# Bias read back behind the inverse's blocks, written earlier; opening by column halves, factor of o and last turn of k moved

## The diff under test

GpSimd sends `bias_rows` out before the load of `levels`, no longer between two scalings of the inverse's stage, and reads `bias_g` back after the 16 transfers of `Db` and `DTb`, no longer ahead of the inverse. The opening is cut by column halves: ScalarE scales the first half of the second token tile, VectorE the second half, TensorE turns the first four column tiles before it waits for the others, and the first half of the first chunk is split in two pieces. Block 3 of the stage `kt` goes from its slot to the next, ahead of `vt`. `output_sums` moves three slots earlier, `output_factor` one. The last quarter of the output is stored in two pieces.

```diff
@@ def slot_stages(n, half):
-    return [STAGE_AT[where]] if where in STAGE_AT else []
+    if where not in STAGE_AT:
+        return []
+    name = STAGE_AT[where]
+    if name == "kt":
+        return [("kt", range(NB - 1))]
+    return ([("kt", (NB - 1,))] if name == "vt" else []) + [(name, range(NB))]
...
+OUT_PIECES = [(0, slice(0, 512)), (0, slice(512, 1024)), (1, slice(0, 512)), (1, slice(512, 768)), (1, slice(768, 1024))]
@@ gpsimd
                 nc.gpsimd.tensor_tensor(csq[k % 4][:].rearrange("p a (t c) -> p (a t) c", t=TT), src, src, ALU.mult).then_inc(conv_sq, 1)
+            pool.wait_ge(pre_dve, 3)
+            pool.dma_start(bias_rows, bias_v[:].unsqueeze(1).to_broadcast([HEADS, 32, 384])).then_inc(bias_out, 16)
             pool.dma_start(levels[:], c_levels).then_inc(levels_in, 16)
...
-            pool.wait_ge(pre_dve, 3)
-            pool.dma_start(bias_rows, bias_v[:].unsqueeze(1).to_broadcast([HEADS, 32, 384])).then_inc(bias_out, 16)
             nc.gpsimd.memset(DTb[:], 0.0).then_inc(d_init, 1)
...
             pool.dma_start(sub_m[:], sub_a).then_inc(sub_in, 16)
             pool.wait_ge(bias_out, 16)
-            for a in range(4):
-                pool.dma_start(bias_g[32 * a:32 * a + 32, :, :],
-                               bass.AP(bias_rows.tensor, P - 1 - 32 * a, [[383, 32], [384 * 32, HEADS], [1, SEQ]])).then_inc(bias_in, 16)
             pool.dma_start(cmp2[:], cmp_w2[0].rearrange("c (k p) d -> p c k d", p=P)).then_inc(cmp2_in, 16)
...
                 pool.dma_start(rows(DTb, s), cells(sub_dt, s)).then_inc(diag_in, 16)
+            for a in range(4):
+                pool.dma_start(bias_g[32 * a:32 * a + 32, :, :],
+                               bass.AP(bias_rows.tensor, P - 1 - 32 * a, [[383, 32], [384 * 32, HEADS], [1, SEQ]])).then_inc(bias_in, 16)
             pool.wait_ge(m_out, TURN_KW + 1)
@@ scalar
-            nc.scalar.activation(xn_sb[:, 1, 512:], x_sb[:, 1, 512:], ACT.Copy, scale=scol["x"][:, 5:6]).then_inc(xn_done, 1)
+            nc.scalar.activation(xn_sb[:, 1, 0:512], x_sb[:, 1, 0:512], ACT.Copy, scale=scol["x"][:, 5:6]).then_inc(xn_done, 1)
             act.wait_ge(raw_first, 16)
-            nc.scalar.activation(w_hi[0][:, 0:KT // 2, :], raw[0][:, 0:KT // 2, :], ACT.Copy).then_inc(first_hi, 1)
+            nc.scalar.activation(w_hi[0][:, 0:2, :], raw[0][:, 0:2, :], ACT.Copy).then_inc(first_hi, 1)
             for k in range(KT):
+                if k == 2:
+                    nc.scalar.activation(w_hi[0][:, 2:KT // 2, :], raw[0][:, 2:KT // 2, :], ACT.Copy).then_inc(first_hi, 1)
@@ vector
-            nc.vector.tensor_scalar(xn_sb[:, 1, 0:512], x_sb[:, 1, 0:512], scol["x"][:, 5:6], None, ALU.mult).then_inc(xn_done, 1)
             dve.wait_ge(pre_pe, 2)
             nc.vector.tensor_copy(cols_b[:], ps[7][:, P:P + NROWS]).then_inc(pre_dve, 1)
-            dve.wait_ge(first_hi, 1)
-            nc.vector.tensor_tensor(w_lo[0][:, 0:KT // 2, :], raw[0][:, 0:KT // 2, :], w_hi[0][:, 0:KT // 2, :].bitcast(f32),
-                                    ALU.subtract).then_inc(first_lo, 1)
+            nc.vector.tensor_scalar(xn_sb[:, 1, 512:], x_sb[:, 1, 512:], scol["x"][:, 5:6], None, ALU.mult).then_inc(xn_late, 1)
             dve.wait_ge(pre_dve, 2)
-            h_low(0, ROW_N1)
+            for q in range(2):
+                dve.wait_ge(first_hi, q + 1)
+                nc.vector.tensor_tensor(w_lo[0][:, 2 * q:2 * q + 2, :], raw[0][:, 2 * q:2 * q + 2, :], w_hi[0][:, 2 * q:2 * q + 2, :].bitcast(f32),
+                                        ALU.subtract).then_inc(first_lo, 1)
+                h_low(0, ROW_N1, (2 * q, 2 * q + 1))
+            h_low(0, ROW_N1, range(KT // 2, KT))
...
+                    if (n, half) == (AT["gz", 3], 1):
+                        output_sums()
                     if (n, half) == (AT["mga", 1], 0):
-                        output_sums()
-                    if (n, half) == (AT["mga", 1], 1):
                         output_factor()
@@ tensor
-            pe.wait_ge(xn_done, TT + 1)
-            to_channels(xn_sb, range(KT), tr_ready)
+            pe.wait_ge(xn_done, TT)
+            to_channels(xn_sb, range(KT // 2), tr_ready)
+            pe.wait_ge(xn_late, 1)
+            to_channels(xn_sb, range(KT // 2, KT), tr_ready)
```

More of the change, by code:

```diff
@@ L349, in hybrid_block @@
         pre_pe, pre_dve, pre_act = sem("pre_pe"), sem("pre_dve"), sem("pre_act")
-        xss, xn_done = sem("xss"), sem("xn_done")
+        xss, xn_done, xn_late = sem("xss"), sem("xn_done"), sem("xn_late")
         tr_ready, h_hi_done, h_lo_done = sem("tr_ready"), sem("h_hi_done"), sem("h_lo_done")
@@ L384, in wait_lo @@
             if s == 0:
-                eng.wait_ge(first_lo, 1)
+                eng.wait_ge(first_lo, 2)
                 eng.wait_ge(second_lo, 1)
@@ L510, in _ @@
                 load_chunk(n)
-            for i in range(4):
+            for i, (t, c) in enumerate(OUT_PIECES):
                 sp.wait_ge(fin, i + 1)
[L513 to L516, removed]
+                sp.dma_start(out[0].rearrange("(t p) d -> p t d", p=P)[:, t, c], out_sb[:, t, c]).then_inc(out_done, 16)
+            sp.wait_ge(out_done, 16 * len(OUT_PIECES))
         @block.gpsimd
@@ L792, in row_differences, with gdn @@
                 ins.then_inc(g_out[u % GRING], 1)
-            def gdn(name):
+            def gdn(name, blocks):
                 if name == "row":
                     return
-                for b in range(NB):
+                for b in blocks:
                     u = stage_use(name, b)
@@ L936, in _ @@
                         nc.scalar.activation(hid_tok[:], ps[6][:, 0:CW], ACT.Copy).then_inc(hid_raw, 1)
-                    for name in slot_stages(n, half):
-                        gdn(name)
+                    for name, blocks in slot_stages(n, half):
+                        gdn(name, blocks)
                     if (n, half) == (AT["ks", 0], 1):
@@ L1457, in _ @@
                     dve.wait_ge(half_done, 2 * len(CHUNKS))
-                t, c = i // 2, i % 2
-                nc.vector.scalar_tensor_tensor(out_sb[:, t, c * 512:(c + 1) * 512], ps[4 + i][:], scol["x"][:, 4 + t:5 + t],
-                                               x1[:, t, c * 512:(c + 1) * 512], ALU.mult, ALU.add).then_inc(fin, 1)
+                bank = ps[4 + 2 * t + c.start // 512][:, c.start % 512:(c.stop - 1) % 512 + 1]
+                nc.vector.scalar_tensor_tensor(out_sb[:, t, c], bank, scol["x"][:, 4 + t:5 + t], x1[:, t, c], ALU.mult, ALU.add).then_inc(fin, 1)
         @block.tensor
@@ L1609, in half_chunk @@
                         for k in range(KT):
-                            pe.wait_ge(first_hi if k < KT // 2 else hi_done, 1)
+                            if k < KT // 2:
+                                pe.wait_ge(first_hi, k // 2 + 1)
+                            else:
+                                pe.wait_ge(hi_done, 1)
                             pe.wait_ge(h_hi_done, k + 1)
@@ L1614, in half_chunk @@
                             if k < KT // 2:
-                                pe.wait_ge(first_lo, 1)
+                                pe.wait_ge(first_lo, k // 2 + 1)
                                 for o, c in both:
```

## What the kernel has to compute

```python
def reference(x, norm1_w, w_in, conv_w, a_log, dt_bias, gdn_norm_w, cmp_pe, cmp_w1, cmp_w2,
              q_norm_w, k_norm_w, rel_bias, w_proj_a, w_proj_b, w_out, norm2_w, w_gate, w_up, w_down):
    for l in range(DEPTH):
        h = rmsnorm(x, norm1_w[l])
        proj = h @ w_in[l]
        (gq, gk, gv, gz, ga, gb, nq, nkv, ngate, mgate) = jnp.split(proj, offsets, axis=-1)
        y_a = gated_deltanet(gq, gk, gv, gz, ga, gb, conv_w[l], a_log[l], dt_bias[l], gdn_norm_w[l])
        y_b = native_sparse_attention(nq, nkv, ngate, cmp_pe[l], cmp_w1[l], cmp_w2[l],
                                      q_norm_w[l], k_norm_w[l], rel_bias)
        gate_a, gate_b = jnp.split(jax.nn.sigmoid(mgate), 2, axis=-1)
        mixed = gate_a * (y_a @ w_proj_a[l]) + gate_b * (y_b @ w_proj_b[l])
        x = x + mixed @ w_out[l]
        h2 = rmsnorm(x, norm2_w[l])
        x = x + (jax.nn.silu(h2 @ w_gate[l]) * (h2 @ w_up[l])) @ w_down[l]

# in gated_deltanet, by chunk:
    sol = lax.linalg.triangular_solve(a_mat + jnp.eye(c), rhs, left_side=True, lower=True, unit_diagonal=True)
    o = rmsnorm(o, gdn_norm_w) * jax.nn.silu(z)
# in native_sparse_attention, for each branch:
    logits = q @ k * scale + rel_bias[rel_bucket(distance)]
```

## Baseline

| | |
|---|---|
| time, median of 3 runs (lowest to highest) | 573.63 us (571.04 to 574.39) |
| profiled execution: its own time, its span | 575.51 us, 573.7 us |
| TensorE busy | 563.1 us (98% of the span) |
| VectorE, ScalarE, GpSimd busy | 387.2, 305.1, 70.7 us |
| mean granted clock of TensorE | 0.993 of full |
| a 1 MB load of w_in from issue to landing, median | 5.3 us |
| `bias_g`, 4 x 256 KB, median to landing | 5.5 us |
| `Db`, `DTb`, 16 x 16 KB, median to landing | 5.5 us |

### One profiled run, no edit

One profiled execution on the slowest core, in us unless ns is written; L12 is line 12 of the kernel. 1 busy time (PEld: TensorE's weight loads), 2 busy tenths in 40 slices (PEclk: granted clock), 3 DMA queues, 4 the chain that ended last, 5 costly groups with the idle time before them and its releaser, 6 DMA issues.

```text
span 573.7 us, 9788 instructions
## 1 busy us (share of the span) xinstructions
PE 563.1 (98%) x3894; PEld 496.6 (87%) x3894; DVE 387.2 (67%) x617; ACT 305.1 (53%) x490; POOL 70.7 (12%) x85
## 2 busy tenths in 40 slices
PE   8999999999799999999999999999999999999997
PEld 8999999899698888888888888898888888888886
DVE  5879978846466653699875574757766656666664
ACT  4768568623345646655563634366555454554542
POOL 3122210964600000005200000000000000000000
PEclk9999999999799999999999999999999999999999
DMA  7944586289934433442354456575476665657631
GB/s 259 286 148 148 161 223 220 68 258 238 271 126 167 140 128 108 147 146 76 107 189 142 146 161 208 155 199 165 149 218 171 197 202 171 199 168 214 181 114 73
DMA packets 99254, 98.17 MB, mean 171 GB/s; under 512 B 4818, under 2 KB 83591, under 8 KB 99210
## 3 DMA queue, kind: packets, MB, share of 16 engines
q1 hardware_dynamic: 96896, 93.63, 52.7%
q0 software_dynamic: 1808, 2.78, 2.4%
q10 hardware_dynamic: 506, 1.14, 0.6%
HBM read 96.39 MB, written 1.84 MB: 171 GB/s over the span
## 4 chain that ended last, share of the span: by engine, by line
PE 91%; DVE 3%; DMA 3%; ACT 1%; issue 1%; ACTq 0%; DVEq 0%
PE ps L1467 18%; PE ps L1469 17%; PE ps L1468 17%; PE ps L1573 14%; PE ps L1576 7%; PE ps L1472 4%; PE ps L1693 4%; DMA raw<-in_w_in 2%; PE ps L1842 2%; PE ps L1816 2%; PE ps L1548 1%; PE ps L1718 1%; DMA rows_b<-in_cmp_pe 1%; DVE w_lo L982 1%; PE ps L1727 1%
## 5 line engine op out<-in xcount | busy, mean ns | idle before, releaser
L982 DVE TENSOR_TENSOR w_lo<-raw,w_hi 128x2048 fp32r<-128x2048 f32 x75 | 173.1, 2308 | 94.8 <-ACT w_hi L629 94.7
L629 ACT ACTIVATE w_hi<-raw 128x2048 fp32r<-128x2048 f32 x75 | 143.4, 1911 | 77.1 <-PE ps L1469 68.1
L1573 PE MATMUL ps<-h_both,w_hi 128*128 128x512 f32 x352 | 122.7, 397 | 0.2 <-issue 0.2
L1576 PE MATMUL ps<-h_both,w_lo 128*128 128x256 f32 x352 | 91.4, 280 | 0.3 <-DVE h_both L1008 0.3
L1467 PE MATMUL ps<-h_both,w_hi 128*128 128x256 f32 x272 | 77.8, 286 | 0.2 <-issue 0.2
L1468 PE MATMUL ps<-h_both,w_hi 128*128 128x256 f32 x272 | 76.9, 283 | 0.0
L1469 PE MATMUL ps<-h_both,w_lo 128*128 128x256 f32 x272 | 76.9, 283 | 0.0
L1573 PEld LDWEIGHTS ps<-h_both,w_hi 128*128 128x128 f32 x352 | 63.9, 188 | 13.8 <-issue 1.4
L1576 PEld LDWEIGHTS ps<-h_both,w_lo 128*128 128x128 f32 x352 | 66.4, 189 | 4.0 <-issue 0.6
L1467 PE MATMUL ps<-w_hi,h_both 128*128 128x512 f32 (+1 forms) x160 | 59.3, 370 | 3.1 <-issue 3.0
L1469 PE MATMUL ps<-w_hi,h_both 128*128 128x512 f32 (+1 forms) x160 | 56.7, 354 | 0.0
(11 more groups left out here) (381 smaller groups left out, 959.4 us busy)
## 6 DMA issues: line engine op xcount, KB each, us to landing
raw<-in_w_in SPq DMA_DIRECT2D x31, 1024.0 KB, 5.3
raw<-in_w_gate SPq DMA_DIRECT2D x22, 512.0 KB, 3.9
raw<-in_w_up SPq DMA_DIRECT2D x22, 512.0 KB, 5.2
raw<-in_w_down SPq DMA_DIRECT2D x11, 1024.0 KB, 4.9
raw<-in_cmp_w SPq DMA_DIRECT2D x8, 1024.0 KB, 7.3
raw<-in_w_proj_a SPq DMA_DIRECT2D x4, 1024.0 KB, 5.5
raw<-in_w_proj_b SPq DMA_DIRECT2D x4, 1024.0 KB, 5.0
raw<-in_w_out SPq DMA_DIRECT2D x4, 1024.0 KB, 5.1
```

The lines of the kernel that those rows point to most:

```text
L629: nc.scalar.activation(w_hi[s % NSPL][:], raw[RAW_OF[n]][:], ACT.Copy).then_inc(hi_done, 1)
L982: nc.vector.tensor_tensor(w_lo[s % NSPL][:], raw[RAW_OF[n]][:], w_hi[s % NSPL][:].bitcast(f32), ALU.subtract).then_inc(lo_done, 1)
L1573: cross = lambda stop: pe.matmul(banks[part][:], hi[:, k, part * P:(part + 1) * P], h_both[:, :, k, :], start=(k == 0), stop=stop)
L1576: end = pe.matmul(banks[part][:, 0:SEQ], lo[:, k, part * P:(part + 1) * P], h_hi[:, k, :], start=False, stop=False)
```

## On the chip

The kernel needs nearly the same time, 0.35% less.

The changed kernel takes 570.95 us (median of 20 executions, 569.92 to 573.36) against 573.35 us of the kernel before (median of 20, 571.04 to 574.66) beside it: ratio 0.9965, 95% interval 0.9952 to 0.9978. It is faster by 2.4 us, 0.4%. The profiled executions show more, 573.7 us of span before and 568.4 after; the one before had taken 575.51 us, longer than each of the 20 timed ones.

The account below looks back on a forecast made before the run. TensorE, busy 98% of the span, was taken to bound the kernel: 573.6 - 6.3 (bias move) - 0.2 (block 3 of kt) - 0.5 (sums and factor) + 0.4 (X4 reached early) = 567.0 us, range 564.5 to 571.5.

Parts of the forecast that it names:

- The mechanism of the wait: At 144 to 147 us TensorE waits for a weight load delayed by the bias reads; moving them removes the 3.0 us wait.
- that term, 6.3 us: Bias read moved behind the block transfers: 3.0 us of wait, about 3.0 of low clock behind, 0.3 ahead, all saved.
- The opening: Start of the kernel, cut by column halves: TensorE runs without a gap once its turns start, so 0 us.
- The split of the last store: End of the kernel, last output quarter stored in two pieces: adds an issue, counted as 0 us.
- The sums and the factor of o: At 250 to 270 us, VectorE busy 18.44 of 20 us: taking them forward saves 0.5 of 1.0 us lost.
- The last turn of k: Block 3 of kt, 95 to 118 us: moving it removes a 0.6 us wait but fills the next slot; 0.2 saved.
- The way to slower: X4, reached 6 us sooner, waits 3 us for blocks, low clock costs 3, a delayed load 2: 575.5 us; slower 0.03.

## Afterwards

### Why the prediction was wrong

**The mechanism of the wait was right.** The prediction said that the read-back of the bias, 1 MB issued at 129.74 us on GpSimd's queue, held up the weight load issued at 131.32, and that TensorE waited behind that load's split. The profile of the kernel before agrees: VectorE, its inverse done at 140.7 us, waits for the load to make the remainder, and TensorE goes on at 146.98, when the remainder is there:

```profile
144.59 2.29 DVE L982 TENSOR_TENSOR w_lo<-raw,w_hi 128x2048 fp32r<-128x2048 f32 x1 [3.92 <-ACT w_hi L629]
```

With the bias move alone, TensorE is busy for 16.00 of 16.00 us at 131 to 147 us instead of 12.99, the load is split within 7.1 us instead of after 11.22, and the kernel takes 569.89 us against 573.09 (ratio 0.9944, 0.9925 to 0.9962). With the bias put back in the changed kernel, the wait is back and the time is that of before (ratio 1.0018, 0.9989 to 1.0047). So the bias move is the whole of the gain. The load needed 9.3 to 11.2 us in three profiles of the kernel before and at most 7.1 without the read-back ahead of it, so the read-back added at least 2.2 to 4.1 us. The Trainium skill says of this, in "DMA: Bandwidth & Descriptors", section "Issuing engines are not separate DMA queues", that transfers started by different engines run on the same 16 DMA engines and interleave. The traces agree: 1 MB on GpSimd's queue delays 1 MB on SyncE's by those 2.2 to 4.1 us.

**The step that failed is the size of that term, 6.3 us.** It was read from one execution as 3.0 us of waiting and 3.3 us of low clock; the bias move alone gained 3.2 us, and taking it out of the changed kernel cost 1.8 (572.77 against 570.95 us, two sets of executions). Part of the 3.3 was counted twice: the 0.3 us ahead of 147 us fell while TensorE stood still, as the last microsecond of the wait shows (TensorE busy for 0.02 of 1.00 us, granted clock 0.64):

```profile
146.00:147.00 1.00, 0.02 (x1) 0.06 (x1) 0.88 (x1) 1.00 (x1) 0.70 (x2) 0.64 1.00 306
```

The rest was no typical loss. That execution took 575.51 us, 2.2 above the median of the 20 timed later and more than the slowest of them. The table ahead of the prediction already had it beside three timed ones of 571.04 to 574.39 us. In two more profiles of the same code the wait is 2.0 and 1.1 us and the clock stays at 1.00, and 29 of 51 executions of the kernel before have no low clock (median 571.66 us; the other 22, 574.08). Timed side by side, the bias move alone (569.89 us, no low clock in 8 executions) saves about 1.7 us against executions of the kernel before without a low clock (571.58), about 3.7 against those with it (573.61), and 3.2 over the medians. The wait varied by 2 us between three executions, and the low clock behind it came in one of the three. Not every low clock need lie there: 10 of 32 executions of the changed kernel have one as well (0.996 or 0.997), though neither of its two profiles has a wait near 144 us.

**The opening was put at 0, and it cost.** The prediction argued that TensorE runs without a gap once its turns start, so that nothing could be won there; it did not ask what could be lost. Cutting the split of the first half chunk in two puts one more operation of ScalarE ahead of the later column tiles, VectorE's remainder of the fifth tile starts 0.5 us later behind the first turn, and TensorE loses 0.2 us at it. With the opening put back the changed kernel takes 569.53 us instead of 570.83. Of these 1.3 us the profiles show 0.4 up to 55 us and 0.35 at a later wait, and the rest was not found. The split of the last store was put at 0 too; from VectorE's first copy of the output to the end of the span it is 5.5 us in the four profiles of kernels with it and 5.3 in the four without, so it seems to cost about 0.2 us. It was not run alone.

**The sums and the factor of o: forecast 0.5 us, about 0.7 in the profiles.** They were moved forward on VectorE, and no run moved them alone. At 250 to 270 us TensorE goes from 18.97 to 20.00 us busy. But the sums, taken forward, now sit on VectorE at 238 us (the rows `cols`), and TensorE waits 0.2 us there (the chain of waits of the changed kernel):

```profile
235.25 0.46 PE ps L1828 x4
235.74 0.49 DVE sc L1273
236.26 0.42 DVE s_nm L1274
236.98 0.69 DVE sc L1284
237.67 1.32 DVE cols L1152 x3
239.37 0.69 DVE cols L1152
240.08 0.70 DVE zs L1328
```

The same work of TensorE stands 4.86 us earlier than before ahead of these rows, 4.40 behind them and 5.59 after 270 us: 0.46 us lost and 1.19 won.

**The last turn of k, moved one slot later: forecast 0.2 us, shown 0.1.** The wait of 0.6 us for VectorE's evacuation did not go; it moved with the block to the next slot and is 0.5 us there.

**The way to slower did not come.** The prediction feared that X4, the stage of the delta rule that uses the inverted blocks, would be reached sooner and wait for their transfers, and took off 0.4 us for it. (Its sum for that way, 3, 3 and 2 us on top of 567.0, gives 575.0 and not 575.5.) X4 starts at 160.82 us in the changed kernel, right behind the products ahead of it, with no wait:

```profile
159.82 1.00 PE ps L1557 x16
160.82 2.01 PE ps L1730 x64
```

The transfers are issued from 144.78 us on, before from 146.30, since the copy of the inverse to memory ahead of them (`sub_dt`) is done 2.3 us after its issue without the bias read beside it, and 5.2 us with it.

So the main cause of the measured 2.4 us: the bias move is worth 3.2 us over the medians (569.89 against 573.09 us), not 6.3, and the cut of the opening gives back about 1.3 of what it and the factor of o win.

### What to carry to other kernels

Before a wait of a profile goes into a sum, compare the profiled execution's own time with the median of the timed ones: where it lies above their range, as 575.51 us did over 571.04 to 574.39, the largest wait in it may be larger than usual, as it was here, and a second profile of the same code tells by how much. The wait behind a transfer on a full DMA stretch had no fixed length here (3.0, 2.0 and 1.1 us), and what the clock lost behind it came in one of three profiles, so such a term is a range. And where a stretch of TensorE has no gap, a change there can still cost: count the operations that it puts ahead of the next operand.

### What the runs showed of the hardware that was not expected

The low clock behind a wait is not the same from execution to execution. In the first profile of the kernel before TensorE stood still for 3.0 us and came back at half the clock, the level of 1.2 GHz, for about 6 us (stretches of 3 us; the third figure from the right is the granted clock):

```profile
147.00:150.00 3.00, 3.00 (x14) 3.00 (x15) 2.23 (x2) 0.94 (x2) 3.00 (x6) 0.50 1.08 349
150.00:153.00 3.00, 3.00 (x16) 2.34 (x19) 2.00 (x5) 0.00 (x0) 3.00 (x7) 0.50 1.13 278
153.00:156.00 3.00, 3.00 (x27) 2.30 (x20) 0.42 (x2) 0.75 (x2) 2.23 (x4) 0.98 1.10 276
```

After 2.0 us it stayed at 2.4 GHz (1.00) in a second profile of the same kernel, and fell in the profile with the bias put back, also after 2.0 us; there TensorE had come back at full clock for 1.3 us before it fell, for about 3.3 us. That last execution shows a low clock in its first microseconds too, where TensorE waited 2.6 us for the small vectors that the opening turns:

```profile
9.00:13.00 4.00, 3.32 (x15) 2.60 (x16) 2.17 (x6) 1.24 (x2) 0.00 (x0) 0.72 0.72 212
```

The other profiles wait 0.5 to 1.9 us at that place and keep 1.00. The opening is thus a second place where executions of one kernel differ.

One small wait goes with the code and not with the execution: at 397 to 404 us TensorE waits 0.5 us in the three profiles of kernels with the cut opening and 0.2 us in the five without it, though the code for that place is the same in the changed kernel and in the one with the opening put back. What causes it was not tried.
